# A macaron block with convolution and windowed attention: the attention units and the norms moved to other places in the order of work

**Profiler page.** One profiled execution on the slowest core, in us unless ns is written; L12 is line 12 of the kernel. 1 busy time (PEld: TensorE's weight loads), 2 busy tenths in 40 slices (PEclk: granted clock), 3 DMA queues, 4 the chain that ended last, 5 costly groups with the idle time before them and its releaser, 6 DMA issues.

```text
span 1724.3 us, 27909 instructions; the slowest of 8 cores (1708.1 to 1724.3 us)
## 1 busy us (share of the span) xinstructions
PE 1621.8 (94%) x9060; PEld 740.4 (43%) x9060; DVE 841.8 (49%) x1465; ACT 527.4 (31%) x1208; POOL 477.1 (28%) x535
## 2 busy tenths in 40 slices
PE   5899999999979999899999999999999999999996
PEld 2455555444334444344344443444443444443442
DVE  3444432555772546575344576723465782332432
ACT  3311112323442323352233244422333361311211
POOL 1001023223342342544122242513124451302002
PEclk9999999999989999999999999999999999999998
DMA  9798758788657768995954592556669875434532
GB/s 210 155 218 181 138 109 180 187 202 210 179 132 173 208 157 211 206 174 93 267 183 136 164 234 85 164 173 178 173 189 214 178 229 192 151 119 157 185 119 99
DMA packets 111292, 297.98 MB, mean 173 GB/s; under 512 B 13936, under 2 KB 35696, under 8 KB 110960
## 3 DMA queue, kind: packets, MB, share of 16 engines
q1 hardware_dynamic: 91040, 228.84, 43.1%
q0 software_dynamic: 19392, 66.27, 25.1%
q10 hardware_dynamic: 720, 1.09, 0.2%
HBM read 301.32 MB, written 67.37 MB: 214 GB/s over the span
## 4 chain that ended last, share of the span: by engine, by line
PE 79%; DMA 8%; DVE 5%; issue 3%; ACT 2%; POOL 1%; SPq 1%; DVEq 0%; ACTq 0%; POOLq 0%
PE ps L673 51%; PE ps L706 17%; PE ps L803 3%; DMA wac<-ws 3%; PE psb L673 2%; DMA RR<-ush 2%; PE ps L744 2%; DMA S<-xT 1%; SPq L1268 1%; DMA ush<-uT 1%; PE ps L780 1%; PE psb L761 1%; DMA ws<-wd 1%; DVE tm L994 1%; PE ps L769 1%
## 5 line engine op out<-in xcount | busy, mean ns | idle before, releaser
L673 PE MATMUL ps<-xnF,ws 128*128 128x512 bf16 x2464 | 559.8, 383 | 19.1 <-DVE tm L994 12.2
L673 PEld LDWEIGHTS ps<-xnF,ws 128*128 128x128 bf16 x2464 | 238.5, 98 | 326.2 <-issue 54.5
L673 PE MATMUL ps<-xnM,ws 128*128 128x512 bf16 x1536 | 354.5, 383 | 5.9 <-DVE xnM L983 4.4
L706 PE MATMUL ps<-Hb,ws 128*128 128x512 bf16 x1232 | 270.8, 379 | 4.1 <-DMA ws<-wd 4.0
L994 DVE SCALAR_TENSOR_TENSOR tm<-tm,ps 128x512 f32<-128x512 f32 (+1 forms) x198 | 127.0, 641 | 260.9 <-ACT tm L861 258.7
L673 PEld LDWEIGHTS ps<-xnM,ws 128*128 128x128 bf16 x1536 | 148.1, 99 | 189.9 <-issue 25.8
L861 ACT ACTIVATE tm<-ps 128x512 f32<-128x512 f32 (+1 forms) x198 | 110.1, 559 | 363.4 <-PE ps L673 362.9
L706 PEld LDWEIGHTS ps<-Hb,ws 128*128 128x128 bf16 x1232 | 119.5, 98 | 150.9 <-issue 9.2
L1151 POOL TENSOR_TENSOR acc<-acc,tm 128x512 f32<-128x512 f32 x56 | 73.2, 1306 | 331.1 <-ACT tm L829 326.8
L673 PE MATMUL ps<-cq,ws 128*128 128x512 bf16 (+1 forms) x992 | 150.2, 306 | 2.9 <-DVE cq L983 2.8
L1002 DVE SCALAR_TENSOR_TENSOR X<-ps,X 128x512 f32<-128x512 f32 x64 | 43.8, 688 | 183.0 <-PE ps L706 179.1
(11 more groups left out here) (162 smaller groups left out, 1524.8 us busy)
## 6 DMA issues: line engine op xcount, KB each, us to landing
ws<-wac SPq DMA_DIRECT2D x225, 512.0 KB, 4.5
ws<-wall POOLq DMA_DIRECT2D x77, 512.0 KB, 8.2
wac<-ws SPq DMA_DIRECT2D x70, 512.0 KB, 8.6
ws<-wdc SPq DMA_DIRECT2D x64, 352.0 KB, 3.1
RR<-ush SPq DMA_DIRECT2D x128, 135.0 KB, 6.9
ws<-wd POOLq DMA_DIRECT2D x48, 352.0 KB, 6.8
wdc<-ws SPq DMA_DIRECT2D x32, 352.0 KB, 6.9
outT<-X SPq DMA_DIRECT2D x32, 256.0 KB, 3.6
```

What stands on the lines that cost most here:

```text
L673: m = mul(p[:, 0:N], lhsT=w[:, c, sub * 128:sub * 128 + 128], rhs=rhs[:, c, 0:N], start=c == 0, stop=c == 7)
L706: m = mul(p[:, 0:N], lhsT=w[:, j, :], rhs=h[:, fc, 0:N], start=fc == 0, stop=fc == NFC - 1)
```

**Starting point.**

| what | value |
|---|---|
| time, median of 3 runs | 1742.38 us (1725.25 to 1747.84) |
| time of the profiled execution | 1725.44 us |
| span of its slowest core | 1724.3 us (the cores: 1708.1 to 1724.3) |
| TensorE busy | 1621.8 us (94%) |
| VectorE, ScalarE, GpSimd busy | 841.8 us (49%), 527.4 us (31%), 477.1 us (28%) |
| mean granted clock of TensorE | 0.982 of full speed |
| chain that ended last | TensorE 79%, DMA 8%, VectorE 5%, issue 3%, ScalarE 2% |

**Reference program.**

```python
x = x + 0.5 * swiglu(rmsnorm(x, ffn1_norm), w_gate1, w_up1, w_down1)
h = rmsnorm(x, mix_norm)
glu_a, glu_b, q, k, v, g_conv, g_attn = split(h @ w_in)
u = glu_a * sigmoid(glu_b)
u = causal_depthwise_conv(u, dw_w, dw_b)                 # per channel, 31 taps
conv_out = silu(layernorm(u)) @ conv_w_proj
q, k = rope(q, positions), rope(k, positions)
attn_out = sliding_window_gqa_sinks(q, k, v, sinks) @ attn_w_o   # softmax over 256 banded keys and a sink
merged = sigmoid(g_conv + b1) * conv_out + sigmoid(g_attn + b2) * attn_out
x = x + merged @ w_out
x = x + 0.5 * swiglu(rmsnorm(x, ffn2_norm), w_gate2, w_up2, w_down2)
out = rmsnorm(x, final_norm)
```

**Patch.** The two streams are put in another order; no instruction's work is changed.

- Attention: from the second step of the gated inputs and convolutions on, there are two `at` in each step (before and behind `conv`), so that all 20 are given out in the 11 steps; none is left behind the last convolution. The gap that the merging demands between two of them (`SLOT`) goes from 1.0 to 0, and the table's GpSimd cost of one from 2.2 to 1.3.
- The layer norm's steps `lna` stand alone behind the last convolution, each 1.0 after the one before by the table; the first two gate projections (`gin`) stand behind its steps 3 and 6.
- The norm ahead of the next tile's mixer (`n2`, `n2x`) moves from the start of that mixer into the output of the gates (`gout`, step 5) of the tile before, for tiles 1 to 3.
- The sum of the norm ahead of the second feed-forward stage (`n3`) moves from behind the output projection to behind the keys and values (`kv`) of the next tile, except for the last tile; the multiplication `n3x` for tile 0 moves from behind the third to behind the eighth down projection of the stage that runs beside it.

```diff
--- before.py
+++ after.py
@@ -23,7 +23,7 @@
 ACC = {"n2": 0, "n3": "wo", "n4": 1}
 NRR = 3
 LAG = 3
-SLOT = 1.0
+SLOT = 0.0
 MAIN, EVERY = (0, 1, 2, 3), (4, 5, 0, 1, 2, 3)
 
 C_FFN1, C_MIX, C_FFN2, C_FIN, C_DWB, C_LNG, C_LNB, C_GBC, C_GBA = range(9)
@@ -58,7 +58,7 @@
     "gu": (3.5, 0.6, 1.4, 0), "dn": (4.75, 0.65, 0.7, 1.3), "n1s": (0, 5.0, 0, 0), "n1": (1.7, 3.9, 0, 0), "n1x": (0, 0, 6.0, 0),
     "n2": (0.7, 3.9, 0, 0), "n2x": (0, 0, 6.0, 0), "n3": (0.7, 3.9, 0, 0), "n3x": (0, 0, 6.0, 0), "n4": (0.7, 3.9, 0, 0), "n4x": (0, 0, 6.0, 0),
     "tabd": (0, 0, 0.8, 0), "taba": (0, 3.8, 0, 0), "kv": (7.8, 2.8, 2.8, 3.5), "q": (2.0, 0.6, 1.4, 1.3), "qend": (0.3, 0, 1.4, 1.3), "glu": (3.5, 0.6, 0.7, 0),
-    "conv": (2.2, 0.65, 0.7, 2.6), "at": (1.1, 2.3, 3.4, 2.2), "lns": (1.4, 4.5, 0.7, 0), "lnb": (0, 0, 0.7, 0), "lna": (0, 1.5, 1.6, 1.3),
+    "conv": (2.2, 0.65, 0.7, 2.6), "at": (1.1, 2.3, 3.4, 1.3), "lns": (1.4, 4.5, 0.7, 0), "lnb": (0, 0, 0.7, 0), "lna": (0, 1.5, 1.6, 1.3),
     "gin": (3.5, 1.4, 0, 0), "gout": (3.5, 0, 1.4, 1.3), "wo": (1.75, 0.65, 0.7, 1.3),
 }
 LEAD = 14.0
@@ -123,7 +123,7 @@
                 s(("pos", i - 1), (("qend", i - 2), 0.0))
         for dc in range(8):
             s(("dn", f, t, dc), *HOLD.get((f, t, dc), []))
-            if dc == 2 and (f, t) in NEXT3:
+            if dc == (7 if (f, t) == (0, 2) else 2) and (f, t) in NEXT3:
                 x = NEXT3[f, t]
                 s(("n3x", x), (("n3", x), 0.3))
         if (f, t) == (1, 2):
@@ -140,10 +140,13 @@
     s = Stream()
     for t in range(NTILE):
         both = (H, t) if t == 0 else (t,)
-        for x in both:
-            s(("n2", x), (("dn", 0, x, 7), 0.3)), s(("n2x", x), (("n2", x), 0.3))
+        if t == 0:
+            for x in both:
+                s(("n2", x), (("dn", 0, x, 7), 0.3)), s(("n2x", x), (("n2", x), 0.3))
         for x in both:
             s(("kv", x), (("n2x", x), -3.0), (("taba", x), 0.0))
+        if t:
+            s(("n3", t - 1), (("wo", t - 1, 7), 0.3))
         for qc in range(8):
             s(("q", t, qc), *([(("q", t, qc - 2), 0.0)] if qc > 1 else []))
         s(("qend", t))
@@ -151,6 +154,8 @@
 
         def at():
             nonlocal k
+            if k == UNITS + 4:
+                return
             s(("at", t, k), *([(("at", t, k - 1), SLOT)] if k else []))
             k += 1
 
@@ -163,30 +168,29 @@
                 s(("uin", t, n - 1))
             if n >= LAG:
                 s(("conv", t, n - LAG), (("glu", t, n - LAG), LEAD))
-        at()
+            if n:
+                at()
         s(("lns", t), (("conv", t, 7), 0.3))
-        at()
         s(("lnb", t), (("lns", t), 0.3))
-        while k < UNITS + 4:
-            at()
-            if k < UNITS + 3:
-                s(("lna", t, 2 * (k - LAG - 11)))
-                s(("lna", t, 2 * (k - LAG - 11) + 1), (("lna", t, 2 * (k - LAG - 11)), 0.0))
-            if k == UNITS + 3:
-                s(("gin", t, 0), *([(("dn", 1, 0, 7), -4.0)] if t == 1 else [])), s(("gin", t, 1))
+        for i in range(10):
+            s(("lna", t, i), *([(("lna", t, i - 1), 1.0)] if i else []))
+            if i in (3, 6):
+                s(("gin", t, i // 6), *([(("dn", 1, 0, 7), -4.0)] if t == 1 and i == 3 else []))
         for dc in range(8):
             s(("gout", t, dc), *([(("lna", t, 9), 0.3), (("at", t, UNITS + 3), 0.3)] if dc == 0 else []))
             if t + 1 < NTILE:
                 s(("tabd", dc, t + 1))
             if dc < 6:
                 s(("gin", t, dc + 2))
+            if dc == 5 and t + 1 < NTILE:
+                s(("n2", t + 1), (("dn", 0, t + 1, 7), 0.3)), s(("n2x", t + 1), (("n2", t + 1), 0.3))
         if t + 1 < NTILE:
             s(("tabd", 8, t + 1))
         for dc in range(8):
             s(("wo", t, dc), *([(("gout", t, 7), 0.3)] if dc == 0 else []))
             if dc == 1 and t + 1 < NTILE:
                 s(("taba", t + 1))
-        s(("n3", t), (("wo", t, 7), 0.3))
+    s(("n3", NTILE - 1), (("wo", NTILE - 1, 7), 0.3))
     return s.items
```

**Estimate beforehand.** The prediction took TensorE as the bound, its matmuls filling 94% of the span; 21 us of idle time won less about 4 us given back made 17 us, from 1742 to 1725 us, range 1698 to 1748.

**After the run.** New time over old: 1.0132, so slower.

The changed kernel takes 1767.79 us (median of 21 runs, lowest 1744.13), the kernel before, timed beside it, 1730.88 us (lowest 1721.63). Their ratio is 1.0132, 95% interval 1.0089 to 1.0175: slower by about 23 us, as between the two lowest times.

The account below looks back on a forecast made before the run.

Parts of the forecast that it names:

- The idle time that could be won: TensorE's waits around the mixers: 13.2 us shifted rows, 10.3 probabilities, 8.2 behind VectorE's masked copies, 3.1 a norm's sum; 34.8 together.
- 60% of 34.8 us of waits: Share of TensorE's idle time around the mixers taken as won by the change: 21 us.
- moved norms: Norms moved around the mixers: claimed hidden behind keys and values; one norm's 3.1 us wait counted among the winnable waits.
- feed-forward steps would go into the doubled steps: Convolution stages: merging puts a feed-forward step into most steps with two attention units, growing them from 6.39 to about 10 us.
- the rival that the prediction named: Convolution stages: fillers missing, doubled steps at VectorE's pace, up to 68 us lost, 1789 us; slower by over 2%: chance 0.07.
- feed-forward steps cover it: Behind the last convolution, where 3.5 of 45 us were lost: feed-forward steps hide the layer norm's chain.
- The other waits, at the start and in the feed-forward stages, stay: TensorE's waits outside the 34.8 us around the mixers were claimed to remain unchanged.
- The give-back: About 4 us lost again to new waits behind a busier VectorE.

**Why the prediction was wrong.**

The prediction was 1725 us, 1% faster than 1742; measured was 1.3% slower than the kernel before, about 23 us. The main cause: the feed-forward steps (the matmuls that fill TensorE's gaps) that the second attention unit draws into the convolution stages are taken from the stretch behind the last convolution, where the layer norm's chain and the reload of X for the last tile then leave TensorE idle and afterwards at half clock. The second tile shows it most: 23.2 us idle between 800 and 900 us instead of 2.3. Putting off only the norm behind that reload took the ratio to the kernel before from 1.0132 to 1.0057, some 13 us less, and giving the second and last tile their old order of attention and layer norm took off all of the loss (0.9993). The numbers below compare one core of each kernel (1720.1 us before, 1746.2 us after).

- **The idle time that could be won was read rightly; that 60% of it came out is partly luck.** The prediction took 60% of 34.8 us of waits, 21 us, and gave no reason for the share. Nearly all of the waits went (31.7 us on this core, 1.9 after): the convolution's for shifted rows (13.6 us), the transposes' for probabilities (10.1 us) and the norm's for its sum (3.9 us) vanish. The idle time of the stretches up to the first and second tile's convolutions and of the third tile falls by 10.6, 6.7 and 3.9 us, 21.2 us in all. The wait for the probabilities is gone with the moved norms alone too, so it was not attention's move that was needed for it.
- **That feed-forward steps would go into the doubled steps was right, its size was not.** A step was put at about 10 us; in the third tile it grew from 6.39 to 14.4 us. VectorE did not become the limit there: TensorE is busy 50.00 of 50 us, VectorE 35.71. So the rival that the prediction named, doubled steps without fillers at VectorE's pace and 1789 us, did not happen.
- **The step that failed: "feed-forward steps cover it", said of the layer norm's chain behind the last convolution.** The same steps were counted twice, first beside the doubled units and then behind them. How many there are is set by which tile's stage is open: none can be added, since the next one waits for this very mixer (first and last tile) or for the reload of X (second tile). From the last convolution to the first gate output the merged list of steps had 11, 22, 19 and 17 feed-forward steps in the four tiles; 6, 6, 21 and 6 are left. Only in the third does a whole gate-and-up stage remain, and with the doubled units in that tile alone (norms moved) the kernel took 0.9963 of the time before. In the first and last tile TensorE waits 8.4 and 8.8 us for the layer norm's last step, where the kernel before had no such wait. In the last tile the idle time behind the convolutions rises from 6.3 to 16.5 us; in the first it is 13.5 before and 14.5 after, since the new wait takes the place of an old one that the moved norms alone had already removed.
- **"The other waits, at the start and in the feed-forward stages, stay" failed with it.** The reload of X follows the end of the first tile's second stage. That stage now ends earlier against the mixer, at 813 us, so final norm, store, load (11.9 us for its last part), squares and norm run beside the layer norm's chain and not beside the gate outputs, and TensorE waits 14.9 us for the squares and 4.4 us for the first normalised X.
- **The half clock was no term of the sum.** After the second tile's hole (14.9 of 22 us idle) the granted clock was 0.50 for 10 us, and 0.56 in 15 us behind the last tile's convolutions of which 5.6 were idle. TensorE's busy time for the same 9060 matmuls rose by 12.5 us, nearly as much as the idle time (13.6 us); as means over more cores the two are 10.3 and 12.1 us. The Trainium skill, "TensorE: Matmul & The Clock Gate", section "Part 1: The HAM clock gate", says that the throttled state is the default and activity releases it; the trace agrees, with 0.50 at the end of the hole and 1.00 again once the matmuls ran on.
- **The moved norms were judged rightly.** Alone they took 0.9972 of the time before. Attention's move without them took 1.0181.

The give-back was put at 4 us, for new waits behind a busier VectorE. It was 47 us on the cores compared: against 21.2 us won, the idle time of the other stretches rose by 34.8 us in sum, of which 20.9 behind the second tile's convolutions and 10.1 behind the last one's, and the busy time at the lower clock rose by 12.5 us.

**What to carry to other kernels.**

Filler work is a stock: before it is moved under one wait, count what is left of it for the next dependency chain, tile by tile, in the merged order. A kernel that is short of filler in one place does not gain from hiding a wait of 10 us if that lays bare a longer chain; here the bare stretches were paid a second time, in matmuls at the lower clock.

A chain that only starts when a stage ends (here store, reload and norm of a tile) moves with that stage: look where it falls after a reordering, and put its consumer behind work that is still there.

**What the runs showed of the hardware.**

In this kernel the price of the holes was about twice their length: between the two cores compared, 13.6 us more idle time came with 12.5 us more busy time for the same 9060 matmuls, at a mean granted clock of 0.968 against 0.983 (12.1 and 10.3 us as means over four and six cores). The last part of the reloaded X took 11.9 us to land, in a stretch with a DMA share of 0.83.
